# Differential attention in a hybrid trunk step: one key tile by three query tiles, with 64-row scores in pairs

## What was changed

Prompt attention now goes by head and by groups of one or three query tiles (one group of one, five of three). A slot is one key tile by up to three query tiles by two maps. The two maps' scores are 64-row matmuls up to 384 columns wide, one on partitions 0 to 63 and one on 64 to 127, into two banks, straight from `qT` and `kT`; the padded copies, their DMAs and `qz` are gone. The distance penalty becomes a bias of the Exp, and in head 0 also a pair of added matmuls. One Exp reads both banks, up to 768 columns (1024 for cached keys). The sums of a group, six of 129 columns, lie in banks 4 and 5, and there is one such set; the next group's values start two slots after the last at the earliest. TensorE issues two slots' scores, then two slots' values. Cached keys have slots of twice the width, one after every fifth prompt slot. Several buffers of later stages move, since `vb` is gone.

```diff
@@ the buffers that matter @@
-        self.pwt = [at("pw%d" % i, o, 2048, BF16) for i, o in enumerate((17856, 18880, 19904, 20928))]
-        self.yaT = self.kT
-        self.stg = at("alstg", 27968, 14336, BF16)
-        self.vb = [at("vb%d" % i, 17856 + 4096 * i, 8192, BF16) for i in range(2)]
+        self.pwt = [at("pw%d" % i, o, 2048, BF16) for i, o in enumerate((30656, 31680, 32704, 52032))]
+        self.yaT = self.qT
+        self.nt = at("nt", 25280, 768)
-        self.t1 = [at("t1_%d" % i, 29640 + 128 * i, 128) for i in range(2)]
-        self.qz = at("qz", 10448, 1024, BF16)
+        self.ks = at("ks", 10448, 512, BF16)
-        self.P = [at("P%d" % i, 51664 + 256 * i, 512, BF16) for i in range(6)]
+        self.P = [at("P%d" % i, 22208 + 512 * i, 1024, BF16) for i in range(6)]
-        self.cw = [at("cw%d" % i, 35008 + 2048 * i, 4096, BF16) for i in range(2)]
-        self.mwk = [at("mwk%d" % i, 17856 + 2048 * i, 4096, BF16) for i in range(2)]
+        self.cw = [at("cw%d" % i, 17856 + 2048 * i, 4096, BF16) for i in range(2)]
+        self.mwk = [at("mwk%d" % i, 35008 + 2048 * i, 4096, BF16) for i in range(2)]
...
@@ slots @@
+    GROUPS = [(0, 1), (1, 3), (4, 3), (7, 3), (10, 3), (13, 3)]
 
     def slots(self):
 
@@ -1965,27 +1955,57 @@
         sample = []
         for s in range(2):
             for hp in range(2):
-                sample += [("s", s, hp, c, hh, half) for c in range(4) for hh in range(2) for half in range(2)]
-                sample += [("n", s, hp, hh) for hh in range(2)]
+                sample += [("s", s, hp, c, hh) for c in range(4) for hh in range(2)]
+                sample.append(("n", s, hp))
         order = []
-        for k, it in enumerate([("p", h, j, i) for h in range(4) for j in range(16) for i in range(j // 2 + 1)]):
+        prompt = [("p", h, g, kt) for h in range(4) for g, (a, m) in enumerate(self.GROUPS) for kt in range(a + m)]
+        for k, it in enumerate(prompt):
             order.append(it)
-            if k % 3 == 2 and k >= 8 and sample:
+            if k % 5 == 4 and k >= 9 and sample:
                 order.append(sample.pop(0))
         return order
 
-    LAG = 3
-
-    def p_tiles(self, it):
-        return min(2, it[2] + 1 - 2 * it[3])
+    LAG = 2
+    RING = 6
+
+    def p_width(self, it):
+
+        h, g, kt = it[1:]
+        a, m = self.GROUPS[g]
+        off = max(0, kt - a)
+        return off, 128 * (m - off)
 
...
+    def value_steps(self):
+
+
+        order = self.slots()
+        at, plan, queue, last = {}, {}, [], None
+        n = 0
+        while len(at) < len(order):
+            if n - self.LAG >= 0 and n - self.LAG < len(order):
+                queue.append(n - self.LAG)
+            done = 0
+            while queue and done < 2:
+                it = order[queue[0]]
+                if it[0] == "p" and it[3] == 0 and last is not None and n < last + 2:
+                    break
+                k = queue.pop(0)
+                assert n - k < self.RING - 1, (n, k)
+                at[k] = n
+                plan.setdefault(n, []).append(k)
+                done += 1
+                if it[0] == "p" and it[3] == sum(self.GROUPS[it[2]]) - 1:
+                    last = n
+            n += 1
+        return order, at, plan
+
...
@@ constants; sp_variant_rows, sp_variants and dve_qz are taken out @@
+    def pool_attn_zero(self, e):
+
         G = self.G
         G["kv_mm"].wait_ge(e, 35)
         G["s_outs"].wait_ge(e, "sample")
+        for t in (self.ALs, self.ABs, self.alkw):
+            e.memset(t[:, :], 0.0)
+        e.memset(self.alqw[:, :], 0.0).then_inc(G["a_zero"].sem, G["a_zero"].up(0))
+
+    def pool_attn_bias(self, e):
+
+        G = self.G
+        e.iota(self.kbi[:, :], pattern=[[128, 16]], base=-13 * 128, channel_multiplier=1, allow_small_or_imprecise_dtypes=True
+               ).then_inc(G["a_stg"].sem, G["a_stg"].up("bias"))
+        G["a_stg"].wait_ge(e, "bias")
+        for h in range(4):
+            x = e.tensor_scalar(out=self.kb[:, 16 * h:16 * h + 16], in0=self.kbi[:, :], scalar1=-192.0 if h else 0.0, scalar2=SLOPES[h],
+                                op0=ALU.add, op1=ALU.mult)
+        x.then_inc(G["a_kb"].sem, G["a_kb"].up(0))
+
+    def sp_attn_consts(self, e):
+        G = self.G
+        G["a_zero"].wait_ge(e, 0)
         G["d_kst"].wait_ge(e, 3)
...
@@ -2237,24 +2217,34 @@
     def pe_attn(self, e):
         G = self.G
         order, ends, seven, glu = self.slot_plan()
+        values = self.value_steps()[2]
         N = len(order)
         G["s_yd"].wait_ge(e, 31)
-        G["d_kc"].wait_ge(e, 4)
+        G["d_kc"].wait_ge(e, "all")
         before = []
-        for n in range(N + self.STEPS):
+
+        def seven_turn(n):
             use = seven.get(n)
-            if use and use[0] == "keys":
-                self.pe_keys(e, use[1], use[2], before)
-            if n < N:
-                self.pe_scores(e, n, order[n])
-            if self.LAG <= n < N + self.LAG:
-                self.pe_values(e, n - self.LAG, order)
             if use and use[0] == "fold":
                 self.pe_sample_fold(e, use[1], before)
             if use and use[0] == "turn":
                 self.pe_attn_turn(e, use[1], use[2], before)
-            if n == glu:
-                self.pe_s5_glu(e)
+
+        for n0 in range(0, N + self.STEPS, 2):
+            for n in (n0, n0 + 1):
+                use = seven.get(n)
+                if use and use[0] == "keys":
+                    self.pe_keys(e, use[1], use[2], before)
+                if n < N:
+                    self.pe_scores(e, n, order[n])
+                if n == n0:
+                    seven_turn(n)
+            for n in (n0, n0 + 1):
+                for k in values.get(n, []):
+                    self.pe_values(e, k, order)
+                if n == glu:
+                    self.pe_s5_glu(e)
+            seven_turn(n0 + 1)
 
     def pe_seven(self, e, seven, sig, key):
 
...
@@ -2278,75 +2268,104 @@
         m.then_inc(G["a_ktr"].sem, G["a_ktr"].up((c, hh)))
 
     def pe_scores(self, e, n, it):
-        G = self.G
-        pt = self.ps[n % 4]
-        if n >= 4:
-            G["a_ex"].wait_ge(e, n - 4)
+
+        G = self.G
+        pair = self.ps[2 * (n % 2)], self.ps[2 * (n % 2) + 1]
+        if n >= 2:
+            G["a_ex"].wait_ge(e, n - 2)
         if it[0] == "p":
-            h, j, i = it[1:]
-            G["d_v%d" % (h % 2)].wait_ge(e, (h, 5))
-            G["d_vk%d" % (h % 2)].wait_ge(e, (1, 1))
-            for t in range(self.p_tiles(it)):
-                kt = 2 * i + t
+            h, g, kt = it[1:]
+            a, m_ = self.GROUPS[g]
+            off, w = self.p_width(it)
+            diag = kt >= a
+            q0 = h * T + (a + off) * 128
+            if diag:
                 for m in range(2):
-                    o = (t * 2 + m) * 128
-                    x = e.matmul(pt[:, o:o + 128], lhsT=self.var_k(h, m, kt), rhs=self.var_q(h, m, j * 128, 128), start=True, stop=kt < j)
-                    if kt == j:
-                        x = e.matmul(pt[:, o:o + 128], lhsT=self.idb[:, :], rhs=self.corr[:, h * 128:(h + 1) * 128], start=False, stop=True)
+                    e.matmul(pair[m][:, 0:128], lhsT=self.idb[:, :], rhs=self.corr[:, h * 128:(h + 1) * 128], start=True, stop=False)
+            for c0, c1 in ((0, 128), (128, w)) if diag and w > 128 else ((0, w),):
+                for m in range(2):
+                    p = 64 * m
+                    x = e.matmul(pair[m][:, c0:c1], lhsT=self.kT[p:p + 64, h * T + kt * 128:h * T + kt * 128 + 128],
+                                 rhs=self.qT[p:p + 64, q0 + c0:q0 + c1], start=not diag, stop=h > 0 and c1 == w)
+            if h == 0:
+                for m in range(2):
+                    p = 64 * m
+                    x = e.matmul(pair[m][:, 0:w], lhsT=self.alkw[p:p + 64, :], rhs=self.alqw[p:p + 64, off * 128:off * 128 + w],
+                                 start=False, stop=True)
         elif it[0] == "s":
-            s, hp, c, hh, half = it[1:]
+            s, hp, c, hh = it[1:]
             h, ch = 2 * hp + hh, self.chunk_of(it)
-            G["a_qz"].wait_ge(e, s * 4 + h)
             G["a_kput"].wait_ge(e, (ch, hh))
-            e.matmul(pt[:, :], lhsT=self.ALs[0:2, :], rhs=self.raw(self.ABs, 0, 2, h * 32 + c * 8 + 4 * half, [[1, 4], [0, 128]]),
-                     start=True, stop=False)
-            for t in range(4):
-                o = hh * 1024 + (4 * half + t) * 128
-                x = e.matmul(pt[:, t * 128:(t + 1) * 128], lhsT=self.kTc[ch % 2][:, o:o + 128],
-                             rhs=self.qz[:, (s * 4 + h) * 128:(s * 4 + h + 1) * 128], start=False, stop=t == 3)
+            for m in range(2):
+                p = 64 * m
+                e.matmul(pair[m][:, :], lhsT=self.ALs[p:p + 64, :], rhs=self.raw(self.ABs, p, 64, h * 32 + c * 8, [[1, 8], [0, 64]]),
+                         start=True, stop=False)
+            for t in range(8):
```

(150 more changed lines are left out.)

204 lines of the change are left out of this document (88 added, 116 removed).

## What the kernel has to compute

```python
def diff_attend(q, k, v, qpos, kpos, lam, mask):
    """q (B,Q,H,2,E), k (B,K,H,2E), v (B,K,H,V) -> (B,Q,H,V) = (softmax1 - lam*softmax2) v."""
    kk = k.reshape(k.shape[:3] + (2, HEAD_DIM))
    s = jnp.einsum('bqhme,bkhme->bhmqk', q.astype(F32), kk.astype(F32)) * (HEAD_DIM ** -0.5)
    dist = jnp.abs(qpos[:, None] - kpos[None, :]).astype(F32)
    s = s - alibi_slopes()[None, :, None, None, None] * dist
    if mask is not None:
        s = jnp.where(mask, s, -jnp.inf)
    p = jax.nn.softmax(s, axis=-1)
    w = p[:, :, 0] - lam * p[:, :, 1]
    return jnp.einsum('bhqk,bkhv->bqhv', w, v.astype(F32))
...
        # prompt: mask = (kpos // 64) <= (qpos // 64); running streams: 4096 cached keys, 64 new ones, no mask
        hp = ffn_half(xp, g_ffn1[l], w_ffn1_gu[l], w_ffn1_d[l])
        up, qp, kp, vp = mix_inputs(hp, g_mix[l], w_in[l])
        yp_ssm, rep, imp = s5_mixer(up, zero_state, zero_state, *ssm)
        yp_att = diff_attn_prompt(qp, kp, vp, lam, lam_init, g_subln[l])
        hp = hp + merge_groups(yp_ssm, yp_att, w_out[l])
        mkp, mvp = mem_kv(mem_prompt, g_mem[l], w_ck[l], w_cv[l])
        hp = hp + cross_attend(hp, g_cross[l], w_cq[l], w_co[l], mkp, mvp)
        xp = ffn_half(hp, g_ffn2[l], w_ffn2_gu[l], w_ffn2_d[l])
```

## Baseline

| what | before |
|---|---|
| time, three runs | 1944.47, 2105.82 and 2148.01 us |
| profiled execution, own time | 1945.65 us |
| span in the trace, slowest core | 1944.1 us |
| spans of the eight cores | 1928.8 to 1944.1 us |
| TensorE busy | 1785.7 us, 92% of the span |
| VectorE busy | 779.9 us, 40% |
| ScalarE busy | 627.4 us, 32% |
| GpSimd busy | 215.8 us, 11% |
| first score matmul of attention starts | 796.9 us |
| last score matmul of attention starts | 1081.9 us |

### Profiler output for the unedited kernel

How to read it: one execution, slowest core, us unless ns; L and a number is a source line. 1 busy time by engine, 2 the same in 40 slices (tenths; PEclk the granted TensorE clock), 3 DMA queues, 4 the chain that set the end, 5 groups by cost and what they waited for, 6 DMA issues and landing times.

```text
span 1944.1 us, 33031 instructions; the slowest of 8 cores (1928.8 to 1944.1 us)
## 1 busy us (share of the span) xinstructions
PE 1785.7 (92%) x11902; PEld 962.1 (49%) x11902; DVE 779.9 (40%) x1823; ACT 627.4 (32%) x1269; POOL 215.8 (11%) x295
## 2 busy tenths in 40 slices
PE   7999999999998998788998889867999999999997
PEld 3444345554454464575777534423344444555555
DVE  4322222441348877544776353133521222222233
ACT  4222212112022233576778334154211121111222
POOL 3112001110036011010110000000012200011000
PEclk9999999999999987799989899988999999999999
DMA  7868605551048237883666633163047880355222
GB/s 168 131 99 118 78 1 132 73 72 29 1 130 136 60 100 152 164 103 55 89 89 149 157 43 44 28 102 44 1 55 89 104 112 1 41 69 66 44 87 87
DMA packets 190877, 160.45 MB, mean 83 GB/s; under 512 B 16262, under 2 KB 174124, under 8 KB 190192
## 3 DMA queue, kind: packets, MB, share of 16 engines
q0 software_dynamic: 153248, 92.01, 36.2%
q1 hardware_dynamic: 37472, 66.33, 12.1%
HBM read 211.69 MB, written 33.59 MB: 126 GB/s over the span
## 4 chain that ended last, share of the span: by engine, by line
PE 75%; DVE 8%; ACT 5%; issue 4%; DMA 4%; POOL 3%; SPq 1%; DVEq 0%; ACTq 0%; POOLq 0%
PE pp L745 17%; PE pp L716 16%; PE pp L709 16%; PE pp L1911 6%; PE pp L2773 3%; PE pp L2332 3%; PE pp L2293 2%; ACT sq L575 2%; PE pp L889 2%; POOL s5et L1361 1%; PE pp L603 1%; DMA ktok<-ck 1%; DMA wi<-w_in 1%; PE pp L2305 1%; PE pp L2301 1%
## 5 line engine op out<-in xcount | busy, mean ns | idle before, releaser
L709 PE MATMUL pp<-xn,wg 128*128 128x512 bf16 (+1 forms) x1760 | 363.2, 348 | 4.5 <-DVE xn L611 4.1
L716 PE MATMUL pp<-xn,wu 128*128 128x512 bf16 (+1 forms) x1760 | 360.7, 348 | 1.8 <-DMA wu<-w_ffn_gu 1.8
L745 PE MATMUL pp<-h,wd 128*128 128x512 bf16 (+1 forms) x1760 | 332.3, 350 | 5.5 <-DVE h L816 3.9
L816 DVE TENSOR_TENSOR h<-pp,sg 128x512 bf16<-128x512 f32 (+1 forms) x220 | 134.5, 612 | 482.5 <-PE pp L716 454.0
L770 ACT ACTIVATE sg<-pp 128x512 bf16<-128x512 f32 (+1 forms) x220 | 117.2, 533 | 487.7 <-PE pp L709 478.3
L709 PEld LDWEIGHTS pp<-xn,wg 128*128 128x128 bf16 x1760 | 159.0, 98 | 171.9 <-issue 10.3
L745 PEld LDWEIGHTS pp<-h,wd 128*128 128x128 bf16 x1760 | 158.0, 98 | 172.5 <-issue 13.2
L716 PEld LDWEIGHTS pp<-xn,wu 128*128 128x128 bf16 x1760 | 159.3, 98 | 169.2 <-issue 4.1
L2392 ACT ACTIVATE P<-pp 128x512 bf16<-128x512 f32 (+1 forms) x352 | 182.5, 583 | 64.4 <-PE pp L2293 32.8
L835 DVE SCALAR_TENSOR_TENSOR hT<-pp,hT 128x512 f32<-128x512 f32 (+1 forms) x80 | 48.5, 610 | 238.7 <-PE pp L745 238.7
L668 POOL DMA_DIRECT2D wg<-w_ffn_gu x44 | 39.6, 899 | 848.5 <-PE pp L716 771.2
(11 more groups left out here) (337 smaller groups left out, 1894.4 us busy)
## 6 DMA issues: line engine op xcount, KB each, us to landing
wg<-w_ffn_gu POOLq DMA_DIRECT2D x44, 512.0 KB, 7.4
wu<-w_ffn_gu POOLq DMA_DIRECT2D x44, 512.0 KB, 9.6
hT<-hsc SPq DMA_DIRECT2D x4, 2176.0 KB, 17.4
xstg<-xp SPq DMA_DIRECT2D x16, 512.0 KB, 6.2
ktok<-ck POOLq DMA_DIRECT2D x16, 512.0 KB, 8.0
vtc<-cv POOLq DMA_DIRECT2D x16, 512.0 KB, 6.1
yp<-yst SPq DMA_DIRECT2D x16, 512.0 KB, 2.6
wd<-w_ffn_d POOLq DMA_DIRECT2D x22, 256.0 KB, 10.7
```

Source lines behind the costliest of these rows:

```text
L709: m = e.matmul(pg[:, 0:w], lhsT=gv[:, kc, j * 128:(j + 1) * 128], rhs=self.fm(self.xn, kc, c0 - s0, c1 - s0, nc_), start=kc == 0, stop=kc ...
L716: m = e.matmul(pu[:, 0:w], lhsT=uv[:, kc, j * 128:(j + 1) * 128], rhs=self.fm(self.xn, kc, c0 - s0, c1 - s0, nc_), start=kc == 0, stop=kc ...
L745: m = e.matmul(pt[:, 0:w], lhsT=wv[:, hc, o * 128:(o + 1) * 128], rhs=self.fm(self.h1, hc, c0 - s0, c1 - s0, nc_), start=hc == 0, stop=hc ...
L816: e.tensor_tensor(out=self.fm(self.h1, hc, c0 - s0, c1 - s0, s1 - s0), in0=self.ps[2 * r + 1][:, 0:w], in1=self.sg[r][:, 0:w], op=ALU.mult ...
```

## Expected

Attention, some 286 us, was taken as bound by TensorE and ScalarE taking turns, neither full. Exps 165, rates and others 12, gate 25 and waits 30 made 232 us; 49 us taken off 1,944 gave 1,895 us, range 1,870 to 1,928.

## On the chip

Run time went up by 2.2%.

The change makes the kernel slower: 1,989 us beside 1,946 to 1,949 us, a ratio of 1.0219 (95% interval 1.0204 to 1.0235), or 43 us. The forecast was 1,895 us. Some executions of this program, whatever the kernel, run with one die or both at a lower clock and some per cent longer; all comparisons here leave them out.

The account below looks back on a forecast made before the run.

Parts of the forecast that it names:

- 165 us of Exps: ScalarE in attention: 240 wider Exps in place of 360, at 0.72 us (768 columns) and 0.9 us (1024), against some 188 us.
- 12 us of rates: Term of the attention sum, given only as 12 us of rates and others, beside the Exps.
- the S5 gate: In attention, a gate stepping at ScalarE's pace for 25 us, taken to stay as it was.
- 30 us of waits: Term of the attention sum: 30 us for waits, within the 232 us.
- ScalarE would stand at its Exps nearly without a break: In attention, two slots' values on TensorE cover two wide Exps, keeping ScalarE nearly always at its Exps; no separate size.
- 12 us for the group ends: In attention, one set of sums makes TensorE wait for VectorE at 24 group ends, perhaps 0.5 us each.
- the 64-row scores of a pair overlap: TensorE in attention: paired scores, up to 384 columns each, overlap; 45 us in place of some 64 us.
- TensorE no longer waits for a load of cached keys: Padded copies' DMAs go, which held up a cached-key load for 23 us of the chain; returns some 8 us.
- The route to "slower" that the forecast named: 64-row halves run one after the other, adding some 45 us of TensorE; about 1,965 us; slower in all 0.05.
- some 20: In attention, about 20 us of work leaves TensorE, and as much leaves ScalarE.
- 64 corrections of the diagonal: TensorE in attention: 64 corrections counted with 1088 prompt scores, together some 64 us at 56 ns each.
- the stretches around attention might give some of the gain back: Stretches around attention may lose some of its gain, so 49 us was taken from 232 us against 286 us.

## Afterwards

### Why the prediction was wrong

**The main cause.** The kernel is 43 us slower (1,989 against 1,946 to 1,949 us) by four losses of schedule, with no gain on ScalarE to pay for them. TensorE issues two slots' scores, then two slots' values, where the old kernel took one slot at a time: putting one slot at a time back shortened attention by 11.3 us (in that edit some transposes also came behind the values and not ahead of them). The transposes of a finished group are due six slots after its end, before VectorE has normalised the rows, ten of the narrower slots in the old kernel: moving them to nine for four of the six groups of a head gave 8.4 us. The last of the cached keys' slots is number 220 of 240, and was 293 of 360: with one after every fourth prompt slot it is 188, attention was 8.2 us shorter, and the output projection, whose `hT` reload waits for the last of them, fell from 100.8 to 87.3 us, its length in the kernel before. All three edits together brought the kernel to 1.0015 (0.9998 to 1.0032) of the time before, from 1.0219. So the schedule is 40 of the 43 us; and even without these losses the new tiling is no faster than the old one. The three edits were not tried on the old kernel.

**Where the forecast's sum failed.** It took attention to be 165 us of Exps, 12 us of rates, 25 us of the S5 gate and 30 us of waits, 232 us. On the slowest core attention took 312 us: the Exps 197 us, and ScalarE's idle time before them 78 us. These two terms, 32 and 48 us too small, make up the 80 us; the gate, 24 us, was right.

**The forecast that the Exps would shrink from 188 to 165 us was wrong.** They grew to 197 us. The estimate put 768 columns at 0.72 us and 1024 at 0.9 us; in an unbroken run six 768-column Exps took 5.09 us, 0.85 us each, as the timeline of the kernel after shows:

```profile
1105.61 5.09 ACT L2419 ACTIVATE P<-pp,kb 128x768 bf16<-128x768 f32 x6 [0.38 <-PE pp L2288]
```

Two terms were mis-sized. A column costs 0.82 to 0.84 ns, (1023 - 602) / (1024 - 512) and (602 - 387) / (512 - 256) by the mean durations of Exps without a bias, and not the 0.6 to 0.7 ns got by dividing busy time by counts, where the overlap of neighbours differs between the two widths. And the change of the distance penalty to a bias operand was left out of the sum: with the bias taken from heads 1 to 3, a 768-column Exp took 809 ns beside 899 ns with it, and of 256 columns one took 471 ns with it beside 387 ns without. Over 204 prompt Exps, 84 to 90 ns each is 17 to 18 us. Without the bias the 197 us would be about 179 us, against 188 us before; the bias takes twice what the fewer instructions save. The Trainium skill, "ScalarE: Activation LUTs", section "What ACT_TABLE_LOAD costs", gives the same two rates: 0.833 ns per element, and about 93 ns more for each pointer operand such as a per-partition bias. The runs here agree, with 0.82 to 0.84 ns and 84 to 90 ns. Taking the bias away returned only 5.4 us of attention with the schedule as it was, so this cost explains little of the loss. That it is what keeps the repaired schedule from a gain is an argument from these sums; no run had both edits.

**The forecast that ScalarE would stand at its Exps nearly without a break was wrong.** It was the larger miss, 78 us of idle time before Exps where the sum had 30 us of waits, and 64 us before; 39.3 us of it stood before the cached-key Exps alone. Two slots' values do cover two Exps in a steady stretch, as the line above shows, but the order that the forecast counted on, two slots' scores and then two slots' values, cost 11.3 us. And TensorE waited at 17 of its 24 transposes of finished rows (20.8 us) and 8 times for the bank that the keys' transposes share with them (11.8 us), with the next scores behind it. After one such pair of waits its granted clock was 0.50 for 6 us. The forecast had no term for these waits; it looked for TensorE's waits at the group ends.

**The forecast of 12 us for the group ends, by the single set of sums, missed the place.** The wait for the sums is 3.1 us in all. The cost of a group end lies in the transposes of its rows, six slots on: 20.8 us.

**Right were** that the 64-row scores of a pair overlap and that TensorE no longer waits for a load of cached keys. At full clock two 384-column scores on the two halves of the rows show together 0.34 us and four of them 0.50 us, so that a second pair adds 0.16 us; each record by itself shows 0.32 us (median):

```profile
1028.00 0.50 PE L2288 MATMUL pp<-qT,kT 64*128 64x384 bf16 x4
...
1029.54 0.34 PE L2288 MATMUL pp<-qT,kT 64*128 64x384 bf16 x2 [0.48 <-ACT P L2419]
```

The route to "slower" that the forecast named, the halves one after the other, did not occur; the kernel became slower by another. TensorE's busy time in attention fell from 248.4 to 239.4 us, 9 us and not some 20. The forecast counted 64 corrections of the diagonal where the old kernel has 128, at its 56 ns 4 us too few; the rest of that gap stays open. The Trainium skill, "TensorE: Matmul & The Clock Gate", section "Part 3: Packing small matmuls — row/col tiling", says that matmuls in distinct row groups run at once; the 0.34 us agree. The 7.5 us wait for a cached-key load is gone. Neither shows in the time of attention, and what each is worth by itself was not measured.

**The forecast that the stretches around attention might give some of the gain back was right in kind and too small.** Of the 54 us of its sum it kept 49, which leaves 5 us; the output projection gave back 13.5 us. TensorE stood 15.2 us for `hT` on the slowest core, and the reload, up to 32.5 us long, was issued 14 us ahead of its use in place of 33. With the cached keys' slots closer together it was issued 48 us ahead, and the wait fell to 1.5 us.

One explanation that seemed likely after the fact found no support: that the scores may run less far ahead of the Exps. The old kernel with the same 1536 columns of lead, three banks in place of four, took 1.0000 (0.9988 to 1.0012) of its time. In the new kernel, whose lead is two slots and not three, it was not tried. How far ScalarE's idle time that is left would give way to a better schedule stays open.

### What to carry to other kernels

When two engines alternate, take the price of a column from mean durations at two widths, not from busy time over count, take the price of a whole instruction from an unbroken run of them, and look at every operand the new instruction gains: a bias moved from TensorE to ScalarE was 84 to 90 ns on each of 204 instructions of an engine that had no time to spare. An order of issue that keeps one engine fed in a steady stretch is to be judged at its interruptions too: here 11.3 us were lost by it. Slots that get wider while their offsets stay counted in slots must have each late consumer (transpose, copy, reload) placed anew, since an in-order engine that comes to one early holds up all behind it. And look for what waits for the last item of an interleaved side stream: here it set when a 32 us reload could start.

### What the runs showed of the hardware

A 1024-column Exp that reads two banks of PSUM took 1023 ns. By the Exps of 256 and 512 columns in one bank, 387 and 602 ns, a column costs 0.84 ns and 1024 of them would take 1032 ns, so the second bank cost nothing here. The bias operand is not free: 899 against 809 ns at 768 columns. And a stall of TensorE costs more than its length: after two waits of 1.95 and 2.21 us with 0.33 us of work between them its granted clock was 0.50 for 6 us, and eight transposes took 1.01 us where they take 0.61 us at the higher level.
